# Modulation tiles four to a head in heads 0 to 4, and the residual's tokens in four loads

**Trace summary.** The page is one execution under the profiler, slowest core; times in us unless marked ns, Lnnn a source line. Parts: engine busy times, 40 slices in busy tenths (PEclk is TensorE's granted clock), DMA queues, the critical chain, the costliest instruction groups (busy, mean ns, idle before and its releaser), DMA issues.

```text
span 2735.3 us, 52336 instructions; the slowest of 8 cores (2712.7 to 2735.3 us)
## 1 busy us (share of the span) xinstructions
PE 2430.9 (89%) x19746; PEld 1379.8 (50%) x19746; DVE 989.0 (36%) x1552; ACT 997.5 (36%) x2041; POOL 405.3 (15%) x420
## 2 busy tenths in 40 slices
PE   1489998799999999388999999997969879999997
PEld 0157776577767777234444444443424324444443
DVE  1634353335555455353311221343161342212222
ACT  2654644254554645145312231422342342212211
POOL 0000111111111111122101110133323101000100
PEclk7699999899999999599999999999989999999998
DMA  8446576664444443755545563772000025554643
GB/s 171 153 97 107 100 124 106 103 108 76 74 93 75 86 84 59 184 70 67 72 74 75 74 84 54 81 104 44 1 1 1 1 36 75 81 82 75 101 89 98
DMA packets 270482, 221.54 MB, mean 81 GB/s; under 512 B 49440, under 2 KB 240544, under 8 KB 269216
## 3 DMA queue, kind: packets, MB, share of 16 engines
q0 software_dynamic: 213312, 151.05, 40.2%
q1 hardware_dynamic: 56928, 67.14, 7.8%
HBM read 336.16 MB, written 33.02 MB: 135 GB/s over the span
## 4 chain that ended last, share of the span: by engine, by line
PE 79%; DMA 8%; DVE 6%; issue 3%; ACT 2%; POOL 1%; DVEq 0%; SPq 0%; ACTq 0%; POOLq 0%
PE ps_b L874 22%; PE ps_b L897 11%; PE ps_b L686 10%; PE ps_b L660 8%; PE ps_b L942 7%; PE ps_b L646 6%; DMA Kx<-ck 5%; PE ps_b L921 3%; PE ps_b L732 1%; PE ps_b L708 1%; PE ps_b L736 1%; PE ps_b L975 1%; PE ps_b L629 1%; DVE sq L1376 1%; DMA wst<-w_mod 1%
## 5 line engine op out<-in xcount | busy, mean ns | idle before, releaser
L874 PE MATMUL ps_b<-hF,wg 128*128 128x512 bf16 x1408 | 335.7, 381 | 10.0 <-ACT rstd L1220 6.8
L874 PE MATMUL ps_b<-hF,wu 128*128 128x512 bf16 x1408 | 333.7, 380 | 0.0
L897 PE MATMUL ps_b<-aT,wd 128*128 128x512 bf16 x1408 | 308.7, 379 | 0.0
L686 PE MATMUL ps_b<-wq,hT 128*128 128x128 bf16 x4736 | 306.0, 224 | 0.0
L686 PEld LDWEIGHTS ps_b<-wq,hT 128*128 128x128 bf16 x4736 | 292.8, 125 | 0.7
L1579 DVE TENSOR_TENSOR aT<-gsb,ps_b 128x512 bf16<-128x512 f32 x176 | 121.0, 688 | 463.6 <-PE ps_b L874 415.2
L660 PE MATMUL ps_b<-hT,wq 128*128 128x512 bf16 (+1 forms) x1216 | 285.1, 379 | 0.0
L1250 ACT ACTIVATE gsb<-ps_b 128x512 f32<-128x512 f32 x176 | 105.1, 597 | 356.9 <-PE ps_b L874 356.7
L1427 DVE TENSOR_TENSOR Pb<-Pf,Eb 128x512 bf16<-128x512 f32 x192 | 132.8, 692 | 271.0 <-ACT Pf L1126 265.9
L942 PE MATMUL ps_b<-uT,dg 128*128 128x512 bf16 x992 | 221.4, 383 | 4.5 <-DVE uT L1714 4.5
L874 PEld LDWEIGHTS ps_b<-hF,wu 128*128 128x128 bf16 x1408 | 138.1, 98 | 167.5 <-issue 2.4
(11 more groups left out here) (197 smaller groups left out, 2928.6 us busy)
## 6 DMA issues: line engine op xcount, KB each, us to landing
wst<-w_mod POOLq DMA_DIRECT2D x24, 1024.0 KB, 16.8
wg<-w_gate POOLq DMA_DIRECT2D x44, 512.0 KB, 7.0
wu<-w_up POOLq DMA_DIRECT2D x44, 512.0 KB, 9.2
wd<-w_down POOLq DMA_DIRECT2D x32, 704.0 KB, 6.5
wq<-wqkv POOLq DMA_DIRECT2D x24, 768.0 KB, 8.0
xstage<-xT SPq DMA_DIRECT2D x8, 2048.0 KB, 8.3
Kx<-ck POOLq DMA_DIRECT2D x96, 128.0 KB, 4.2
Vx<-ck POOLq DMA_DIRECT2D x96, 128.0 KB, 3.7
```

Of the source, the lines that this page charges most:

```text
L686: ins = pe.matmul(ps[:, qi * 128:(qi + 1) * 128], hT[:, k, tlo:tlo + 127 * r + 1:r], wq[b][:, k, 256:384], start=(k == 0), stop=(k == KC - 1))
L874: ins = pe.matmul(ps[:], wt[:, k, j % 2 * 128:j % 2 * 128 + 128], hcols(hF, p)[:, k, :], start=(k == 0), stop=(k == KC - 1))
L897: ins = pe.matmul(ps[:], wd[q % 2][:, j, :], aT[:, j, p % 2 * 512:p % 2 * 512 + 512], start=(j == 0), stop=(j == NJ - 1))
```

**Timings so far.**

| | before |
|---|---|
| median of 3 runs | 2750.61 us (2748.38 to 2758.83) |
| profiled execution, own time | 2737.51 us |
| its span on the slowest core (6) | 2735.3 us |
| spans of the 8 cores | 2712.7 to 2735.3 us |
| TensorE busy | 2430.9 us (89%) |
| VectorE, ScalarE, GpSimd busy | 36%, 36%, 15% |
| mean granted TensorE clock, core 6 | 0.950 |
| chain that ended last | TensorE 79%, DMA 8%, VectorE 6% |

**Reference program.**

```python
mod = jax.nn.silu(c) @ w_mod[i] + b_mod[i]           # w_mod: 2 x 1024 x 6144
sh1, sc1, g1, sh2, sc2, g2 = jnp.split(mod[:, None, :], 6, axis=-1)
h = rms_norm(x, g_mix[i]) * (1 + sc1) + sh1
out, st = dilated_mixture(h, w_qkv[a], w_o[a], rel_bias, bufs)   # or conformer_conv
x = x + g1 * out
h = rms_norm(x, g_ffn[i]) * (1 + sc2) + sh2
x = x + g2 * swiglu(h, w_gate[i], w_up[i], w_down[i])
```

**Change tried.** Modulation tiles 4 to 23 go into units 0 to 4, four to a unit, each ahead of another fifth of the unit's steps instead of two together after the eighth step. Their loads are issued one unit ahead as before; those of unit 0 follow the first norm. The residual's 2048 tokens are loaded in four pieces of 512. The first, and the two small tails, go at once; the second waits for a point in the last unit, and the third and fourth for the first tile of the output projection of the piece before theirs. VectorE waits for each piece at its first use, and for the tails where they are added.

```diff
-    MOD_UNIT = {i: 1 + (i - 4) // 2 for i in range(4, 24)}
+    MOD_UNIT = {i: (i - 4) // 4 for i in range(4, 24)}
...
-        ORDER += steps_u[:8] + mods + steps_u[8:]
+        k = len(steps_u) // 5
+        for i in range(5):
+            ORDER += mods[i:i + 1] * (i < 4) + steps_u[i * k:(i + 1) * k if i < 4 else len(steps_u)]
...
-        wo_ld, xr_ld = steps("wo_ld", 16), steps("xr_ld", 16)
+        wo_ld, xr_ld, xrT_ld = steps("wo_ld", 16), loads("xr_ld", 4), steps("xrT_ld", 16)
...
             for w in attention_end():
                 dve.wait_ge(*w)
-            dve.wait_ge(*xr_ld.at("xs"))
...
                 dve.wait_ge(*mm.full.at(key))
+                if key[0] == "wo" and f == 0:
+                    dve.wait_ge(*xr_ld[p].at(p))
                 x = xr[:, f, p * 512:(p + 1) * 512]
...
                 dve.wait_ge(*t_full.at(key))
+                if key == "wo":
+                    dve.wait_ge(*xrT_ld.at("xs"))
...
             load_unit(1)
+            for i in range(4, 8):
+                load_mod(i)
             for u in range(24):
...
             sp.wait_ge(*mm.full.at(("v", 23, len(V_GROUPS[0]) - 1)))
-            sp.dma_start(out=xr[:, :, 0:2048], in_=xT[:, :, 2048:SEQ]).then_inc(*xr_ld.tick("x"))
-            sp.dma_start(out=xr[:, :, 2048:2080], in_=xT[:, :, 2016:2048]).then_inc(*xr_ld.tick("xh"))
-            sp.dma_start(out=xr[:, :, 2080:NCOL], in_=xsT).then_inc(*xr_ld.tick("xs"))
+            sp.dma_start(out=xr[:, :, 0:512], in_=xT[:, :, 2048:2560]).then_inc(*xr_ld[0].tick(0))
+            sp.dma_start(out=xr[:, :, 2048:2080], in_=xT[:, :, 2016:2048]).then_inc(*xrT_ld.tick("xh"))
+            sp.dma_start(out=xr[:, :, 2080:NCOL], in_=xsT).then_inc(*xrT_ld.tick("xs"))
+            for p in range(1, 4):
+                sp.wait_ge(*mm.full.at(("wo", p - 1, 0)) if p > 1 else nd.full.at((23, 4)))
+                sp.dma_start(out=xr[:, :, p * 512:(p + 1) * 512], in_=xT[:, :, 2048 + p * 512:2560 + p * 512]).then_inc(*xr_ld[p].tick(p))
```

**Outcome.** The kernel now needs 1.1% less time.

The median went from 2754.72 to 2723.23 us; the ratio is 0.9888, with a 95% interval of 0.9853 to 0.9923. That is 31 us less, where 50 were forecast.

A forecast was written before the change was run, and what follows sets the result against it. TensorE was taken to bound the kernel, falling back only where cache tiles (Kx) arrive late. 45 - 8 + 13 + 2 - 2 = 50 us off 2750.6 gave about 2701 us, range 2672 to 2728.

The forecast's parts named there:

- Step 1: Attention, 350 to 650 us: moving 12 tiles away from Kx loads saves about 45 us, 32.5 idle plus some 13 clock.
- Step 2: Attention: the matmuls of the 12 tiles only move into heads 0 to 4, with no time counted for them.
- Step 3: Heads 0 to 4: DMA already 0.93 busy behind paired loads, tiles wanted about when they land; 8 us lost.
- Step 4: Kx wait behind residual and output weights: 13 us off 31.3, 2 us for clock, 2 us back to later collisions.
- The way to the other side: Heads 0 to 4: loads can't follow four tiles a head, over 80 us lost, about 2780 us; slower 0.02.

**Why the prediction was right in kind, and 19 us too large.**

**The main cause, as forecast.** The kernel became 31 us faster (median 2754.7 to 2723.2 us; ratio 0.9888, interval 0.9853 to 0.9923) because the loads of the modulation tiles no longer stand ahead of cache tiles (Kx) in GpSimd's queue. With those loads cut to an eighth and nothing else changed, units 5 to 10 of the kernel before fell from 271.9 to 237.1 us: the loads had cost 34.8 us there. The change takes these units to 228.5 us, and 228.3 us is what they take with the small loads too, so nothing of that cost is left. The other 8.8 us are the twelve tiles' matmuls, which went elsewhere.

**Step 1, what the waits cost: 45 us forecast, 34.8 measured.** The prediction added 32.5 us of idle time and 13 us for the lower clock, on the core of the page. On that core units 5 to 10 fell by 278.1 - 228.4 = 49.7 us, 8.8 of which are the tiles' own work, leaving 41. Its idle time there fell from 32.5 to 2.8 us, by 30, which leaves 11 for the clock: both terms were near. What made the sum too large is that this core was one of those that waited most. By core the units took 265.5 to 278.7 us, and TensorE was idle for 22 to 34 us in them.

**Step 2, "their matmuls only move": right in the sum.** With small loads, so that the loads don't count, twelve tiles cost 237.1 - 228.3 = 8.8 us where they were. Where they went they cost 187.0 - 178.1 = 8.9 us in units 0 to 4 and 26.5 - 25.5 = 1.0 us ahead of unit 0.

**Step 3, what the loads cost in their new place: 8 us forecast, 21.5 measured.** This is the step that failed. The prediction asked only whether a tile lands before its own matmuls, and set 16 us against a median landing of 16.8 us. That much was safe: TensorE waited 0 to 4.5 us for tiles by core, 2.2 us in the mean. It didn't ask what else the same DMA engines carry in units 0 to 4. The first two tiles now load during the V projection of unit 0, and a 64 KB store of the value window took 7.4 us instead of 1.9. ScalarE waited 18.2 us for the two staging buffers of these stores, where it had waited 1.5 us, and then TensorE waited for the PSUM banks that ScalarE and VectorE empty. With the loads cut to an eighth, 8.0 us came back ahead of unit 0 and 13.5 us in units 0 to 4. With the window stores cut to a sixteenth instead, 6.5 and 7.3 us came back. So the stores are at least two thirds of this cost: the small ones still held ScalarE up, for 8.7 us against 15.9 before unit 0. The trace gives the 13.5 us another division. In units 0 to 4 TensorE's idle time rose by 8.3 us over the kernel with small loads, of which about 3 were behind copies of keys, 2.5 behind copies of values and 2 behind tiles. The other 5 us are what a granted clock of 0.97 instead of 1.00 costs there.

The Trainium skill, in "DMA: Bandwidth & Descriptors", section "Issuing engines are not separate DMA queues", says that transfers started by ScalarE, SyncE or GpSimd run on the same 16 DMA engines and interleave. The trace agrees: the stores that slowed are issued by SyncE, the tiles by GpSimd, and the stores went from 1.9 to 7.4 us.

**Step 4, the residual in four loads: 13 us net forecast (13 us of waiting and 2 us of clock gained, 2 us given back to later collisions), 4.8 measured.** The gain was sized well: the longest wait for a cache tile fell from 31.3 to 17.7 us, and the stretch from unit 22 to the output projection from 90.8 to 77.4 us. The give-back wasn't 2 us but 8.6: the output projection went from 90.8 to 99.4 us. With the residual part alone the two were -14.2 and +8.0 us, so it is that part's own doing. The third and fourth pieces are loaded during the output projection, where sample jobs also load cache tiles behind the first gate and up weights; one such cache tile was in flight for 18.7 us instead of 12.0, and TensorE's waits for cache tiles in that stage rose from 4.0 to 4.9 us by core to 10.5 to 15.6 us. Over the end of the attention and the output projection together they took 35.2 to 37.3 us by core, in two waits, and now take 31.4 to 36.0 us, in three: the waiting was mostly moved, not removed. That the third piece, issued beside that tile's load, is what delays it is read from the trace alone; loading it at another point wasn't tried.

**The sum.** Per core: -34.8 for the waits, +0.6 for the matmuls (8.0 and 1.4 over the kernel before, less 8.8), +21.5 for the loads, -4.8 for the residual, -17.5 us in all. The mean of the eight cores fell by 12.5 us between the two profiles, as the first stage and the stages behind were 2.0 and 2.9 us longer, which no experiment explains. The profile of before was a quick execution: over 29 executions its cores average 2731.8 us, over three of the kernel after 2710.8, so 21 us is the better figure for the mean, good to a few us, as sets of executions of one kernel differ by 4 us. The metric takes the slowest core, and that gains about 4 us more: the waits for cache tiles hit the cores unequally (units 5 to 10 took 264 to 284 us by core in one profile of before, 227 to 229 after), and the slowest stood 13.4 us above the mean before and 9.4 after. It stood 9.8 us above it with the tiles moved alone, and 16.1 us with the residual in pieces alone. 21 and 4 make 25 us, within the interval of the measured 31 (1.1%, 0.8 to 1.5%).

That the measured time lies within the stated range (2672 to 2728 us, 5 us from its end) is in part luck. Three terms erred the same way, by 10, 13.5 and 8 us, and the 17.5 us that were left would have given about 2733 us from the 2750.6 us that the forecast set out from. The slowest core's extra gain, and what differs from set to set, stood in no step of the prediction.

**The way to the other side.** A slower kernel was to come if each of 20 tiles kept TensorE waiting for 3 us, at a granted clock of 0.9. TensorE waited for tiles at most four times on any core, 4.5 us at most in all, and the granted clock in units 0 to 4 was 0.96 to 0.99.

**What to carry to other kernels.**

Before a load is moved into a "free" stage, list what else uses the DMA engines there, stores included, and what has only two buffers behind it; the wait will show on that buffer and not on the load that was moved. Splitting a big load saves its wait only if the later pieces find a stretch where nothing urgent stands in the same line: compare the sum of such waits over both stages, not the longest one. Measure what loads cost a stage by cutting their bytes with the compute left in place, and read a change for the slowest core from the spans of all cores over several executions.

**What the runs showed of the hardware.**

- Small matmuls and their weight loads overlap, so times of single ones don't add up. A tile has 32 matmuls of 17 columns, 171 ns each by the trace, and 32 weight loads of 96 ns, but two tiles together kept TensorE busy for 1.77 us, 0.9 us a tile, and the twelve tiles of units 5 to 10 for 10.6 us. Moving them took 8.8 us out of the stage. Counting 32 times 96 ns, 3 us a tile, is over three times too much.
- Units that meet no contention repeat closely: units 11 to 21 took 421.7 to 422.4 us on all cores in every kernel here. That makes the eight-core mean of a stage a sharper measure than the total time, whose interval was 0.7% wide.
- Where the units before them ran more evenly, the cores' last stretch grew a little: 93.4 us with the modulation part alone and 95.6 us with small loads in the kernel before, against 90.8. Whether that is the cores' large loads coinciding wasn't tried.
